# The last MLP block's square sums, output scaling and inverse roots spread differently over the engines

## The diff under test

In `final`, group 2 gets its square sums by eight matmuls, as group 0 had before. All inverse roots of `final` stay in the PSUM bank of the sum. Groups 2 and 0 get a second Exp that writes the inverse root to SBUF as well; for channel blocks 6 and 7 of group 2 and 4 to 7 of group 0, ScalarE multiplies by the weight in place and GpSimd by the inverse root from SBUF. In the last step the second product of group 0 is recorded ahead of the first product of group 3 and no longer woven with it.

```diff
--- before.py
+++ after.py
@@ -615,7 +615,7 @@
 
     acc = [0]
 
-    def stats(t0, n, own=False, summed=False):
+    def stats(t0, n, own=False, summed=False, bank=None, both=False):
 
         v = S.vb("ps")
         mms = []
@@ -643,13 +643,22 @@
                 P_(v)[:, 0:n], ones.ap(), sqt.ap()[:, si * 512:si * 512 + n], start=(dc == 0), stop=(dc == NDC - 1)),
                 [("sq", si * 1024, si * 1024 + 2 * n), ("ones", 0, 1)], n))
         ch = S.chain(mms, v)
-        if summed:
+        if summed if bank is None else bank:
             RK = [(v.key, 0, 1)]
             ev = S.op("act", lambda e: e.activation(out=P_(v)[:, 0:n], in_=P_(v)[:, 0:n], func=AF.Ln, bias=epsd.ap()[:, 0:1], scale=1.0),
                       reads=[(v.key, 0, 1), ("epsd", 0, 1)], writes=RK, cost=c_act(n), vbs=[v], table="ln")
             S.evac(ch, ev)
+            if both:
+                ri = rsi[0]
+                rsi[0] = 1 - ri
+                ro, rk = rstd[ri].ap()[:, 0:n], [(("rstd", ri), 0, 512)]
+                ev.glue = S.op("act", lambda e: e.activation(out=ro, in_=P_(v)[:, 0:n], func=AF.Exp, scale=-0.5),
+                               reads=RK, writes=rk, cost=c_act(n), vbs=[v], table="ln")
+                ev = ev.glue
             ev.glue = S.op("act", lambda e: e.activation(out=P_(v)[:, 0:n], in_=P_(v)[:, 0:n], func=AF.Exp, scale=-0.5),
                            reads=RK, writes=RK, cost=c_act(n), vbs=[v], table="ln")
+            if both:
+                return (Bank(v, 0, n), RK), (Fixed(ro), rk)
             return Bank(v, 0, n), RK
         ri = rsi[0]
         rsi[0] = 1 - ri
@@ -1081,7 +1090,11 @@
             else:
                 m1 = mm1(l, b, (hb(g), n, 0), ao, n)
                 m2 = mm2(l, b, t0, n if g < 4 else 256, 256 if g == 4 else 0, 384 if g == 4 else 0, ao, n, 0)
-                weave(m1, pend)
+                if l == 1 and b == 7 and g == 3:
+                    for f in pend + m1:
+                        f()
+                else:
+                    weave(m1, pend)
                 if b == 7 and prevg is not None and after is not None:
                     after(prevg)
                 prevg = g if b == 7 else None
@@ -1298,18 +1311,32 @@
         v_out(outs)
         norm(1, 1, 4)
 
+    SHARE = {2: (6, 7), 0: (4, 5, 6, 7)}
+
     def final(g, off=0, nn=None, own=False):
         t0, n = GR[g]
         t0 += off
         if nn is not None:
             n = nn
-        R, RK = stats(t0, n, own, summed=nn is None and g != 0)
+        share = SHARE.get(g, ()) if nn is None else ()
+        if share:
+            (R, RK), (Rp, RPK) = stats(t0, n, summed=False, bank=True, both=True)
+        else:
+            R, RK = stats(t0, n, own, summed=nn is None and g in (4, 1), bank=True)
         for d in range(0, NDC, 2):
             S.base = S.clk + 30.0
             for dc in (d, d + 1):
                 xs = xT.ap()[:, dc, t0:t0 + n]
+                xk = XK(t0, t0 + n, [dc])
+                if dc in share:
+                    S.base = S.clk + 20.0
+                    S.op("act", lambda e, xs=xs, dc=dc: e.activation(out=xs, in_=xs, func=AF.Identity, scale=vcol(VFG + dc)),
+                         reads=xk + VR, writes=xk, cost=c_act(n) + 0.05)
+                    S.op("pool", lambda e, xs=xs: e.tensor_tensor(out=xs, in0=xs, in1=Rp.ap(), op=ALU.mult), reads=xk + RPK, writes=xk, cost=c_pool(n))
+                    S.base = S.clk + 30.0
+                    continue
                 S.op("dve", lambda e, xs=xs, dc=dc: e.scalar_tensor_tensor(out=xs, in0=xs, scalar=vcol(VFG + dc), in1=R.ap(), op0=ALU.mult, op1=ALU.mult),
-                     reads=XK(t0, t0 + n, [dc]) + RK + VR, writes=XK(t0, t0 + n, [dc]), cost=c_stt(n), vbs=R.vbs)
+                     reads=xk + RK + VR, writes=xk, cost=c_stt(n), vbs=R.vbs)
             oo = 8 * t0 + d * n
             S.base = None
             S.op("sp", lambda e, d=d, oo=oo: e.dma_start(out=o_y.ap()[:, oo:oo + 2 * n].rearrange("p (c t) -> p c t", t=n), in_=xT.ap()[:, d:d + 2, t0:t0 + n]),
```

## The program it belongs to

```python
def rms_norm(x, g):
    xf = x.astype(jnp.float32)
    y = xf * lax.rsqrt(jnp.mean(xf * xf, axis=-1, keepdims=True) + EPS)
    return (y * g.astype(jnp.float32)).astype(x.dtype)

def channel_mlp(h, w1, w2):
    a = jax.nn.relu(h @ w1)
    return (a * a) @ w2

def trunk(...):
    for i in range(DEPTH):
...
        x = x + g1 * y
        h = modulate(x, norm_g[i, 1], sh2, sc2)
        x = x + g2 * channel_mlp(h, mlp_w1[i], mlp_w2[i])
    return rms_norm(x, final_g), ...
```

## Where the time went without the edit

| | us |
|---|---|
| time, median of 3 | 1302.1 (1301.3 to 1302.87) |
| the profiled execution | 1302.05 |
| its span, slowest core (3) | 1300.5 |
| spans of all cores | 1296.9 to 1300.5 |
| TensorE busy | 1236.8 (95%) |
| VectorE busy | 769.9 (59%) |
| ScalarE busy | 584.7 (45%) |
| GpSimd busy | 134.0 (10%) |

### One profiled run, no edit

The page is one execution under the profiler, slowest core; times in us unless marked ns, Lnnn a source line. Parts: engine busy times, 40 slices in busy tenths (PEclk is TensorE's granted clock), DMA queues, the critical chain, the costliest instruction groups (busy, mean ns, idle before and its releaser), DMA issues.

```text
span 1300.5 us, 21745 instructions; the slowest of 8 cores (1296.9 to 1300.5 us)
## 1 busy us (share of the span) xinstructions
PE 1236.8 (95%) x7481; PEld 662.0 (51%) x7481; DVE 769.9 (59%) x1478; ACT 584.7 (45%) x1088; POOL 134.0 (10%) x164
## 2 busy tenths in 40 slices
PE   3299999999999999999999999999999999999995
PEld 0156565555555555545444555554555555454543
DVE  4287856545454554568777768754545455454577
ACT  5349443333333333367534665433333333333474
POOL 0000000000000000055220230000000000000060
PEclk9599999999999999999999999999999999999998
DMA  9989936524342433311100025521303031100025
GB/s 256 200 140 172 160 62 114 98 41 92 64 92 46 91 66 66 66 33 34 33 1 1 1 55 100 106 40 27 65 1 66 1 66 33 34 1 1 1 86 191
DMA packets 23881, 91.08 MB, mean 70 GB/s; under 512 B 2768, under 2 KB 10192, under 8 KB 15696
## 3 DMA queue, kind: packets, MB, share of 16 engines
q0 software_dynamic: 9392, 67.34, 29.2%
q1 hardware_dynamic: 14384, 22.35, 5.6%
HBM read 145.43 MB, written 11.01 MB: 120 GB/s over the span
## 4 chain that ended last, share of the span: by engine, by line
PE 87%; DMA 5%; DVE 3%; ACT 2%; issue 2%; POOL 1%; SPq 0%; DVEq 0%; ACTq 0%; POOLq 0%
PE ps L1032 35%; PE ps L1006 34%; PE ps L1272 5%; PE ps L1185 4%; PE ps L1155 3%; DMA ring<-w_pack 2%; PE ps L848 2%; DMA xT_sb<-x_pack 2%; ACT hT_sb L708 1%; DMA arena<-wsp_pack 1%; PE ps L587 1%; PE ps L642 1%; PE ps L1187 1%; DVE xT_sb L1311 1%; DVE hT_sb L711 1%
## 5 line engine op out<-in xcount | busy, mean ns | idle before, releaser
L745 DVE SCALAR_TENSOR_TENSOR xT_sb<-ps,modT,xT_sb 128x512 f32<-128x512 f32 (+3 forms) x728 | 459.1, 637 | 432.4 <-PE ps L1032 386.5
L1032 PE MATMUL ps<-arena,ring 128*128 128x384 bf16 (+3 forms) x2624 | 521.9, 343 | 1.0 <-DVE arena L755 0.9
L1006 PE MATMUL ps<-hT_sb,ring 128*128 128x384 bf16 (+2 forms) x2592 | 519.7, 345 | 0.0
L1012 ACT ACTIVATE arena<-ps 128x384 bf16<-128x384 f32 (+3 forms) x324 | 169.8, 528 | 498.9 <-PE ps L1006 498.8
L1032 PEld LDWEIGHTS ps<-arena,ring 128*128 128x128 bf16 x2624 | 253.9, 98 | 217.3 <-issue 2.2
L1006 PEld LDWEIGHTS ps<-hT_sb,ring 128*128 128x128 bf16 x2592 | 251.1, 98 | 216.3 <-issue 0.2
L1014 ACT ACTIVATE arena<-arena 128x384 bf16<-128x384 bf16 (+3 forms) x324 | 180.6, 561 | 26.9
L562 POOL DMA_DIRECT2D ring<-w_pack x62 | 33.2, 536 | 843.1 <-PE ps L587 307.6
L634 POOL TENSOR_TENSOR sq<-sq 128x512 f32<-128x512 f32 (+3 forms) x77 | 88.8, 1153 | 181.0 <-ACT sq L630 175.0
L630 ACT ACTIVATE sq<-xT_sb 128x512 f32<-128x512 f32 (+1 forms) x88 | 50.2, 578 | 46.7 <-DVE xT_sb L745 30.9
L639 ACT ACTIVATE sq<-xT_sb 128x384 bf16<-128x384 f32 (+3 forms) x128 | 55.3, 496 | 25.7 <-DMA xT_sb<-x_pack 12.0
(11 more groups left out here) (102 smaller groups left out, 541.4 us busy)
## 6 DMA issues: line engine op xcount, KB each, us to landing
ring<-w_pack POOLq DMA_DIRECT2D x62, 1024.0 KB, 9.3
xT_sb<-x_pack SPq DMA_DIRECT2D x3, 1536.0 KB, 25.5
xT_sb<-x_pack SPq DMA_DIRECT2D x2, 2048.0 KB, 18.8
y_pack<-xT_sb SPq DMA_DIRECT2D x8, 512.0 KB, 2.8
y_pack<-xT_sb SPq DMA_DIRECT2D x8, 384.0 KB, 2.8
ring<-w_pool POOLq DMA_DIRECT2D x1, 1024.0 KB, 24.2
y_pack<-xT_sb SPq DMA_DIRECT2D x4, 256.0 KB, 3.0
arena<-sp_pack POOLq DMA_DIRECT2D x1, 736.0 KB, 25.2
```

The source lines that it names most:

```text
L745: nodes.append(S.op("dve", lambda e: e.scalar_tensor_tensor(out=xs, in0=P_(v)[:, 0:n], scalar=mcol(l, vG, dco), in1=xs, op0=ALU.mult, op1= ...
L1006: mms = [(lambda e, dc=dc: e.matmul(P_(v)[:, 0:n], pv(key, 512)[:, dc, fc * 128:(fc + 1) * 128], hT.ap()[:, dc, c0:c0 + n], start=(dc == 0 ...
L1012: ev = S.op("act", lambda e: e.activation(out=av, in_=P_(v)[:, 0:n], func=AF.Relu), reads=[(v.key, 0, 1)], writes=ak, cost=c_act(n), vbs=[v])
L1032: mms.append((lambda e, fc=fc, av=av: e.matmul(P_(v)[:, 0:w], pv(key, 1024)[:, fc, dco * 128:(dco + 1) * 128], av, start=(fc == 0), stop=( ...
```

## On the chip

About level: a run takes 0.22% less time than it did.

The changed kernel takes 1299.62 us (median of 11) against 1302.1 before (median of 11): ratio 0.9978, 95% interval 0.9968 to 0.9987, so 0.22% faster: 2.5 us by the medians, 2.9 by the ratio. The profiled execution's span is 1297.5 us against 1300.5. A few executions of either kernel were disturbed and far longer; the ratio and all traces leave them out, the medians do not.

A forecast was written before the change was run, and what follows sets the result against it. TensorE bounds to about 1282.7 us, then VectorE. Last inverse roots at 1285.03 plus 1.8, then scalings of 3.2, 2.2 and perhaps 0.7 us: end near 1293.0 instead of 1294.8, 1.8 us gained, so 1300.3 us, range 1298.3 to 1302.6.

The forecast's parts named there:

- The way and the place: Behind TensorE, VectorE bounds the end; six scalings, 3.6 us, leave it, so its end comes 1.8 us sooner.
- seven more sum matmuls: TensorE, third group's sum: eight matmuls of 512 columns instead of one cost 1.5 us more, all on the path.
- a wait for ReLU's squares: TensorE, between the fourth group's products: its sum, 1.30 us, covers most of the wait; 0.3 us allowed.
- what TensorE's delay costs VectorE: VectorE's end: the fifth group's inverse roots come 1.8 us later, with that group's scalings behind them.
- the inverse root of the fifth and last group (group 3): Comes at 1285.03 us plus 1.8; from there VectorE has that group's scalings left, 3.2 and 2.2 us.
- 0.7 us of others: VectorE's end: perhaps 0.7 us of the fourth group's scalings is also left after the fifth group's inverse roots.
- the relieved work: VectorE's end: six scalings taken away, two of 0.70 us and four of about 0.55 us, 3.6 us.
- Group 2's scalings, forecast to start 3 us sooner: VectorE: square sums skip a row of GpSimd additions, so these start some 3 us sooner, where VectorE has gaps.
- Reading inverse roots from PSUM changes little: Scalings in the final stage: taking inverse roots from PSUM changes little; no size given.
- the last store and the program's end: Rest of the span behind VectorE's last scalings: 5.7 us.

## Looking back

### Why the prediction was right, and where its terms were off

Main cause: VectorE has less to do at the end. From the sum of group 4 on (an event that the traces of all kernels share) it works 40.5 us instead of 43.9, since ScalarE and GpSimd took over six scalings, and stands idle only 0.8 us more. So its last scaling ends 2.61 us sooner, on all eight cores within 0.02 us (48.42 instead of 51.03 us behind that sum), and the stores follow closely enough that the span ends 2.4 us sooner. With the scaling of group 0's four blocks shared alone in the kernel before, VectorE ended 2.11 us sooner; with all six blocks back on VectorE in the changed kernel, 1.57 us of the gain was lost.

- The forecast was 1300.3 us (1.8 us less) with a range from 1298.3 to 1302.6; measured were 1299.62 us and 0.22%. The way and the place were right. The range reached from 0.5 us slower to 3.8 us faster, so it tested little of the size.
- TensorE was forecast to lose 1.5 us to seven more sum matmuls and 0.3 us to a wait for ReLU's squares. It lost 1.53 us, 0.32 of it that wait; the rest is under 1.5 us since short stalls of some 0.5 us in all, which the second product of group 3 had before, are gone. But the sum doesn't cost what its matmuls take: with group 2's sum back on GpSimd the second product ended 0.46 us later still, as TensorE then waited 1.7 us for the squares. The matmuls fill time in which TensorE would mostly have waited in the new order.
- VectorE was forecast to end 1.8 us sooner; it was 2.6. The mis-sized term is what TensorE's delay costs VectorE. The forecast started from the inverse root of the fifth and last group (group 3), 1.8 us later than before, and put that group's scalings and 0.7 us of others behind it, so the delay came off the relieved work (3.6 us, measured 3.43) in full. Measured, the root came 1.33 us later, 42.56 us behind group 4's sum, and did not set the end: VectorE was at group 0's scalings until 43.13. It runs without a gap from the second product of group 3 on (before, from 28.8 us behind group 4's sum on), and of TensorE's 1.53 us only 0.82 became idle time of VectorE. Group 2's scalings, forecast to start 3 us sooner, started 1.7 us sooner (28.2 instead of 29.9 us behind group 4's sum).
- "Reading inverse roots from PSUM changes little" failed. It was argued from equal durations in the kernel before, 605 ns from PSUM and 609 ns from SBUF for 384 columns; but those from PSUM were mostly taken beside GpSimd's additions, those from SBUF all with GpSimd idle. With the roots back in SBUF the kernel took 1300.82 us, and VectorE ended 1.83 us later. Beside GpSimd's multiplications a scaling of 512 columns then took 1.53 us instead of 0.74, one of 384 took 1.45 instead of 0.60. The two excesses are 1.64 of the 1.83 us. The PSUM roots are what lets GpSimd and VectorE scale side by side; where the two don't meet they aren't needed, as with group 0's scaling shared alone, its root in SBUF, no scaling grew. The Trainium skill states such a rule in "SBUF — State Buffer", section "Who interferes with whom": a VectorE instruction with two SBUF inputs contends with a GpSimd one that reads SBUF; one with at most one SBUF input, outside VectorE's two-port modes, doesn't. The trace agrees with that rule: beside GpSimd a scaling takes 0.74 us (512 columns) and 0.60 us (384) with the root in PSUM, 1.53 and 1.45 us with both tensors in SBUF.
- The forecast took the stretch behind VectorE, "the last store and the program's end", as constant at 5.7 us. It nearly held for the whole change (6.0 before, 6.3 after), but not for parts of it. With only group 0's scaling shared, it grew to 7.05 us and gave 1.0 of 2.1 us back. In every kernel that stores all of y the span ends 4.6 us behind the end of SyncE's last store issue, and with only group 0's scaling shared that issue started 1.4 us behind VectorE's end instead of 0.4, since an issue took 0.69 us in the median instead of 0.37. With group 2's stores left out of that kernel the issues were back at 0.37 us, the stretch shrank to 5.5 us and the time went from 1300.54 to 1299.33 us: so it is the stores in flight that hold up the issues. Their stream was then full: 329 to 361 GB/s over 3 us. The Trainium skill, "DMA: Bandwidth & Descriptors", section "Specifications", has a limit of about 358 GB/s between HBM and one core. The trace's full stretches are near that limit.
- The sum on TensorE thus pays in stores too, by the traces: VectorE's last scaling of group 2 ends 33.8 instead of 41.5 us behind group 4's sum, and the group's stores leave sooner. With that sum back on GpSimd VectorE lost 0.56 us and the span 1.26. What the unwoven order alone is worth in time stays open: with it taken back the span ended 0.7 us later, VectorE 0.06, and the ratio (0.9988, 0.9979 to 0.9997) overlaps that of the whole change.

The parts' losses, taken back one by one (1.57, 0.56, 0.06 and 1.83 us at VectorE's end), sum to 4.0 us where the whole is worth 2.6: they depend on each other and can't be added. With all scalings back on VectorE, for one, it had 3.3 us more work but 1.7 us less idle time.

### What to carry to other kernels

When an end stage is given to another engine, follow three ends, not one: the engine that was relieved, the engines that feed it, and the engine that issues the stores behind it; 1.0 of 2.1 us of relief went into longer store issues when only one part was made. Before sharing elementwise work between VectorE and GpSimd, look at where both read: an operand moved to PSUM let them run side by side here. And a step that costs TensorE columns may be free if it fills a wait for ScalarE, as the seven sum matmuls did here.

### What the runs showed of the hardware that wasn't expected

VectorE's scaling with both tensors in SBUF took 1.53 us (512 columns) and 1.45 us (384) when it started beside a GpSimd multiplication that reads SBUF, 0.74 and 0.60 us otherwise; GpSimd's own mean rose from 1281 to 1492 ns (512) and from 1000 to 1075 ns (384), in each case by one long instruction (1.71 and 1.31 us). With one of VectorE's tensors in PSUM neither grew.

In the 10 us up to VectorE's end SyncE's store issues took 0.37 us in the median, and 0.69 us (0.98 at most) when the stores took 3.9 instead of 2.9 us to land. The end of the span followed the end of the last issue by 4.60 to 4.61 us on all 56 core traces of the seven kernels that store all of y, while the last data had landed 2.0 to 3.2 us before it.

From group 4's sum on, TensorE's and VectorE's ends on all eight cores agreed to within 0.05 us, so that traces could tell shifts of 0.1 us apart which the times, with intervals of some 0.09% each way, could not.
